# Another order for the last two experts of a streamed mixture-of-experts layer

### What does this kernel compute?

```python
logits = xf @ router_w + router_b
top_vals, top_idx = lax.top_k(logits, 4)
gate_w = softmax(top_vals)
combine = einsum('tk,tke->te', gate_w, one_hot(top_idx, 32))
for e in range(32):
    gu = xf @ w_gate_up[e] + b_gate_up[e]
    gate = minimum(gu[:, :1024], 7.0)
    up = clip(gu[:, 1024:], -7.0, 7.0)
    y = ((up + 1.0) * gate * sigmoid(1.702 * gate)) @ w_down[e] + b_down[e]
    moe = moe + combine[:, e:e + 1] * y
h = h + moe
```

### What was edited?

Expert 31's activations are transposed between chunks 1 and 2 of expert 30's down projection, and copied to a buffer of their own, the space of `gate`. The gather for a further round moves before chunk 3 of expert 30. The last step begins with chunk 0 of expert 31's down projection, which accumulates in bank 3 rather than 2; then follow both spreads of the step, the second into banks 0 and 1 rather than 6 and 7, the transposes of `gsel`, and chunks 1 to 3. The last chunk is loaded in two halves, and each half of its matmuls waits for its own.

```diff
+        last_actT = gate.rearrange("p (a b) -> p a b", a=4)
...
+            def load_last(e, s):
+
+                rows = dn[bass.ds(e, 1), 3].rearrange("e p n -> (e p) n")
+                sp.dma_start(slot(s)[:, 0:D], rows[:, 0:D]).then_inc(last_half, 16)
+                sp.dma_start(slot(s)[:, D:2 * D], rows[:, D:2 * D]).then_inc(slot_full[s], 16)
...
+                    elif end and j == BODY - 1:
+                        load_last(g * UNROLL + u, s)
...
+                take_actT(r * E + E - 2, actT)
+                take_selT(r * E + E - 1)
+                sigmoid(r * E + E - 1)
+                take_actT(r * E + E - 1, last_actT)
+                take_y(bank[2], r * PER_ROUND + (PRE + PER_ROUND - 4))
+                take_selT(r * E + E)
+                take_y(bank[3], r * PER_ROUND + (PRE + PER_ROUND))
...
-                add_expert(n, 1)
+                add_expert(n, 1, 0 if end == 3 else 6)
...
                 for c in range(4):
-                    q = u * EC + KT + c
-                    pe.wait_ge(slot_full[body_slot(q)], body_full(q, g, r))
-                    down(c, slot(body_slot(q)))
+                    if end == 2 and c == 2:
+                        transpose_act(n + 1)
+                    if end == 2 and c == 3:
+                        pe.wait_ge(sel_ready, r * (E // 2) + (E // 2 + 1))
+                        gather(0)
+                    down_chunk(c, g, r, u)
+
+            def last_step(n, g, r):
+
+                def chunk(c):
+                    q = (UNROLL - 1) * EC + KT + c
+                    s = body_slot(q)
+                    if c < 3:
+                        pe.wait_ge(slot_full[s], body_full(q, g, r))
+                        down(c, slot(s), last_actT, bank[3])
+                    else:
+                        def half(i):
+                            if i == 0:
+                                pe.wait_ge(last_half, 16 * (r + 1))
+                            else:
+                                pe.wait_ge(slot_full[s], body_full(q, g, r))
+                        down(c, slot(s), last_actT, bank[3], half)
+
+                pe.wait_ge(actT_sb, n + 1)
+                chunk(0)
+                pe.wait_ge(y_sb, n + 1)
+                pe.wait_ge(selT_sb, n + 1)
+                pe.wait_ge(add_sb, n * (2 * NT) + 1)
+                spread(0)
+                spread(1, 0)
+                pe.wait_ge(gsel_ready, n + 1)
+                transpose_gsel()
+                for c in range(1, 4):
+                    chunk(c)
```

More of the change, by code:

```diff
@@ L331, in build @@
         add_ps, add_sb = sem("add_ps"), sem("add_sb")
+        last_half = sem("last_down_half")
         def ret_bank(t, hd):
@@ L612, in sigmoid, with take_actT, take_y, expert_step @@
                 S.activation(sig, gate, ACT.Sigmoid, scale=ALPHA).then_inc(sig_sb, 1)
-            def expert_step(n, used, end=False):
+            def take_actT(n, dst):
                 act.wait_ge(actT_ps, n + 1)
-                S.copy(actT, four(bank[3][:])).then_inc(actT_sb, 1)
+                S.copy(dst, four(bank[3][:])).then_inc(actT_sb, 1)
+            def take_y(src, used):
+                act.wait_ge(chunk_used, used)
+                S.copy(y, src[:]).then_inc(y_sb, 1)
+            def expert_step(n, used):
+                take_actT(n, actT)
                 take_selT(n + 1)
[L619 to L622, removed]
+                sigmoid(n + 1)
+                take_y(bank[2], used)
             take_selT(0)
@@ L631, in _ @@
                         expert_step(r * E + g * UNROLL + u, r * PER_ROUND + g * BODY + (PRE + HEAD + (u + 1) * EC))
-                for u in range(UNROLL):
+                for u in range(UNROLL - 2):
                     e = (GROUPS - 1) * UNROLL + u
-                    expert_step(r * E + e, r * PER_ROUND + (PRE + min(HEAD + (e + 1) * EC, PER_ROUND)), end=(e == E - 1))
+                    expert_step(r * E + e, r * PER_ROUND + (PRE + HEAD + (e + 1) * EC))
+                take_actT(r * E + E - 2, actT)
[5 more added lines that the diff above has]
+                take_y(bank[3], r * PER_ROUND + (PRE + PER_ROUND))
         @block.vector
@@ L922, in activate, with add_expert @@
                 V.tensor_tensor(act_o, up, sig, ALU.mult).then_inc(act_sb, 1)
-            def add_expert(n, t):
+            def add_expert(n, t, b=6):
                 dve.wait_ge(add_ps, n * NT + (t + 1))
@@ L928, in add_expert @@
                     o = h[:, t, j * 512:(j + 1) * 512]
-                    V.tensor_tensor(o, o, bank[6 + j][:], ALU.add).then_inc(add_sb, 1)
+                    V.tensor_tensor(o, o, bank[b + j][:], ALU.add).then_inc(add_sb, 1)
             def expert_step(e, n, chain, used, u, end=0):
@@ L1242, in gather, with spread @@
                 ins.then_inc(xg_ps, 1)
-            def spread(t):
+            def spread(t, b=6):
                 for j in range(2):
                     r0 = CAP * j
-                    ins = T.matmul(bank[6 + j][:], selT[r0:r0 + CAP, t, :], y[r0:r0 + CAP, :], start=True, stop=True)
+                    ins = T.matmul(bank[b + j][:], selT[r0:r0 + CAP, t, :], y[r0:r0 + CAP, :], start=True, stop=True)
                 ins.then_inc(add_ps, 1)
@@ L1284, in xg_of, with transpose_act, down, down_chunk @@
                 return part[:, k % 4, c * CAP:(c + 1) * CAP]
-            def down(c, src):
+            def transpose_act(n):
+                pe.wait_ge(act_sb, n + 1)
+                for jj in range(2):
+                    for i in range(2):
+                        b = 2 * jj + i
+                        ins = T.transpose(bank[3][:, b * P:(b + 1) * P], act_o[:, 256 * jj + i:256 * jj + 256:2], ident)
+                ins.then_inc(actT_ps, 1)
+            def down(c, src, left=actT, o=bank[2], half=None):
                 for i in range(2):
+                    if half is not None:
+                        half(i)
                     for j in range(2):
-                        lhs = actT[:, 2 * (c % 2) + i, CAP * (c // 2):CAP * (c // 2 + 1)]
-                        ins = T.matmul(bank[2][CAP * j:CAP * (j + 1), :], lhs, src[:, i * D + j * 512:i * D + (j + 1) * 512],
+                        lhs = left[:, 2 * (c % 2) + i, CAP * (c // 2):CAP * (c // 2 + 1)]
+                        ins = T.matmul(o[CAP * j:CAP * (j + 1), :], lhs, src[:, i * D + j * 512:i * D + (j + 1) * 512],
                                        start=(c == 0 and i == 0), stop=(c == 3 and i == 1))
                 ins.then_inc(chunk_used, 1)
+            def down_chunk(c, g, r, u):
+                q = u * EC + KT + c
+                pe.wait_ge(slot_full[body_slot(q)], body_full(q, g, r))
+                down(c, slot(body_slot(q)))
             def expert_step(n, g, r, u, end=0):
@@ L1305, in expert_step @@
                 spread(0)
-                if end < 3:
-                    add_bias(n + 1)
-                    pe.wait_ge(xg_sb, n + 2)
+                add_bias(n + 1)
+                pe.wait_ge(xg_sb, n + 2)
                 for k in range(KT):
                     if k == 4:
[L1311 to L1316, removed]
+                        transpose_act(n)
                         pe.wait_ge(add_sb, n * (2 * NT) + 3)
@@ L1320, in expert_step @@
                         transpose_gsel()
-                        if end == 3:
-                            pe.wait_ge(sel_ready, r * (E // 2) + (E // 2 + 1))
-                            gather(0)
                         if end < 2:
                             pe.wait_ge(xg_sb, n + 3)
[L1326 to L1329, removed]
+                    c = u * EC + k
@@ L1330, in expert_step @@
+                    pe.wait_ge(slot_full[body_slot(c)], body_full(c, g, r))
+                    gate_up(k, slot(body_slot(c)), xg_of((u + 1) // 2, (u + 1) % 2, k))
                 pe.wait_ge(actT_sb, n + 1)
                 for c in range(4):
-                    q = u * EC + KT + c
-                    pe.wait_ge(slot_full[body_slot(q)], body_full(q, g, r))
-                    down(c, slot(body_slot(q)))
+                    if end == 2 and c == 2:
+                        transpose_act(n + 1)
@@ L1350, in _ @@
                         expert_step(r * E + g * UNROLL + u, g, r, u)
-                for u in range(UNROLL):
+                for u in range(UNROLL - 1):
                     expert_step(r * E + (GROUPS - 1) * UNROLL + u, GROUPS - 1, r, u, end=u)
+                last_step(r * E + (E - 1), GROUPS - 1, r)
+                pe.wait_ge(add_sb, r * (E * 2 * NT) + (E * 2 * NT + 1))
             pe.wait_ge(y_sb, rounds * E + 1)
```

### Where does the old version spend its time?

One profiled execution on the slowest core, in us unless ns is written; L12 is line 12 of the kernel. 1 busy time (PEld: TensorE's weight loads), 2 busy tenths in 40 slices (PEclk: granted clock), 3 DMA queues, 4 the chain that ended last, 5 costly groups with the idle time before them and its releaser, 6 DMA issues.

```text
span 1116.7 us, 13515 instructions
## 1 busy us (share of the span) xinstructions
PE 1023.4 (92%) x5135; PEld 393.1 (35%) x5135; DVE 285.3 (26%) x620; ACT 107.6 (10%) x217; POOL 30.3 (3%) x28
## 2 busy tenths in 40 slices
PE   7899998999999999999999999999999999999986
PEld 3664544333333333332223333333332233223322
DVE  2241444322322222222122221222222222122222
ACT  2031112000000000000000000000000000000000
POOL 1520100000000000000000000000000000000000
PEclk9989898999999999999999999999999999999999
DMA  9953165999999999999999999999999999999995
GB/s 299 388 231 114 38 264 187 423 421 421 421 422 421 422 421 422 422 422 421 421 422 422 422 421 422 422 422 422 422 421 422 422 422 421 422 423 421 422 421 223
DMA packets 64886, 425.43 MB, mean 381 GB/s; under 512 B 6848, under 2 KB 7872, under 8 KB 15488
## 3 DMA queue, kind: packets, MB, share of 16 engines
q1 hardware_dynamic: 64864, 425.13, 92.8%
HBM read 424.06 MB, written 1.05 MB: 381 GB/s over the span
## 4 chain that ended last, share of the span: by engine, by line
PE 43%; DMA 30%; SPq 20%; DVE 2%; issue 2%; ACT 1%; POOL 0%; DVEq 0%; POOLq 0%; ACTq 0%
DMA ring<-in_w_down 29%; PE bank L1278 18%; SPq L399 12%; SPq L402 7%; PE bank L1291 7%; PE bank L1016 3%; PE bank L1247 3%; PE bank L1171 3%; PE bank L1036 2%; PE bank L1240 2%; DMA area<-in_x_middle 1%; PE bank L1315 1%; PE bank L1271 1%; PE bank L1055 1%; PE bank L1252 0%
## 5 line engine op out<-in xcount | busy, mean ns | idle before, releaser
L1278 PE MATMUL bank<-ring,area 128*64 128x512 f32 x2048 | 458.9, 596 | 13.5 <-DMA ring<-in_w_gate_up 13.1
L1291 PE MATMUL bank<-ring,area 128*64 128x512 f32 x1024 | 242.2, 601 | 53.2 <-DMA ring<-in_w_down 53.2
L1278 PEld LDWEIGHTS bank<-ring,area 128*64 128x64 f32 x2048 | 136.6, 136 | 294.9 <-issue 223.1
L929 DVE TENSOR_TENSOR h<-h,bank 128x512 f32<-128x512 f32 x128 | 82.1, 683 | 261.4 <-PE bank L1247 261.4
L1291 PEld LDWEIGHTS bank<-ring,area 128*64 128x64 f32 x1024 | 66.5, 136 | 226.8 <-issue 116.6
L883 DVE TENSOR_TENSOR area<-bank,table 128x512 f32<-128x512 f32 x32 | 22.1, 691 | 219.1 <-PE bank L1240 217.7
L915 DVE TENSOR_SCALAR area<-bank 128x512 f32<-128x512 f32 x32 | 22.1, 692 | 218.9 <-PE bank L1278 218.9
L1247 PE MATMUL bank<-area 64*128 64x512 f32 x256 | 72.3, 641 | 2.2 <-ACT area L622 1.5
L1016 PE MATMUL bank<-ring,xT 128*128 128x512 f32 (+1 forms) x128 | 54.8, 568 | 7.7 <-DMA ring<-in_w_in 7.7
L1240 PEld LDWEIGHTS bank<-area 128*128 128x128 bf16 x792 | 45.5, 99 | 26.7 <-issue 25.1
L1240 PE MATMUL bank<-area 128*128 128x128 bf16 x792 | 51.2, 222 | 1.4 <-DVE area L868 1.4
(11 more groups left out here) (166 smaller groups left out, 388.5 us busy)
## 6 DMA issues: line engine op xcount, KB each, us to landing
ring<-in_w_gate_up SPq DMA_DIRECT2D x256, 1024.0 KB, 26.6
ring<-in_w_down SPq DMA_DIRECT2D x128, 1024.0 KB, 26.7
ring<-in_w_in SPq DMA_DIRECT2D x10, 1024.0 KB, 15.9
ring<-in_w_out SPq DMA_DIRECT2D x4, 1024.0 KB, 15.0
ring<-in_mixer_table SPq DMA_DIRECT2D x1, 1136.0 KB, 19.2
xT<-in_xT SPq DMA_DIRECT2D x2, 544.0 KB, 5.2
ring<-in_w_in SPq DMA_DIRECT2D x2, 512.0 KB, 6.2
h<-in_x SPq DMA_DIRECT2D x1, 1024.0 KB, 9.4
```

What stands on the lines that cost most here:

```text
L929: V.tensor_tensor(o, o, bank[6 + j][:], ALU.add).then_inc(add_sb, 1)
L1278: ins = T.matmul(bank[f][CAP * j:CAP * (j + 1), :], lhs, src[:, c0:c0 + 512], start=False, stop=(k == KT - 1))
L1291: ins = T.matmul(bank[2][CAP * j:CAP * (j + 1), :], lhs, src[:, i * D + j * 512:i * D + (j + 1) * 512], start=(c == 0 and i == 0), stop=(c ...
```

### How long did it take before?

| what | value |
|---|---|
| time, median of 3 runs | 1116.42 us (1114.17 to 1118.67) |
| the profiled execution: its time | 1118.61 us |
| the profiled execution: its span in the trace | 1116.7 us |
| PE busy | 1023.4 us, 92% |
| DVE, ACT, POOL busy | 26%, 10%, 3% |
| mean rate of loads over the span | 381 GB/s |
| rate in most slices of the expert loop | 421 to 423 GB/s |
| mean granted TensorE clock | 0.989 of full speed |

### Did it help?

About level: a run takes 0.24% less time than it did.

Over 20 executions each, the new kernel took 1114.13 us in the median (1111.12 to 1116.30) and the kernel before 1116.60 us (1113.81 to 1119.29). The ratio is 0.9976, 95% interval 0.9967 to 0.9985: faster by 0.24%, or 2.7 us (1.7 to 3.7). The span of the profiled execution fell from 1116.7 to 1112.7 us.

What follows compares the result with a forecast made beforehand. Weight loads bound the kernel almost to its end, then TensorE's backlog: from 1096.4, 1.8 + 2.0 + 0.4 + 5.3 is 9.5 us, ending near 1105.9 instead of 1109.1, 3.2 off 1116.4. Predicted 1113.3 us, range 1111.3 to 1116.0.

Steps and rivals of the forecast that it cites:

- The bound: At the kernel's end: TensorE's backlog sets the time; loads are practically over by 1102 to 1104 us.
- The sum: Expert 31's pieces from chunk 0 on: 9.5 us, last matmul ending near 1105.9 instead of 1109.1, 3.2 us off 1116.4.
- The stall of 0.70 us for the reuse of banks: Inside TensorE's backlog at the end: one stall of 0.70 us for the reuse of the spread banks.
- Expert 30 ends about 0.4 us later: Expert 30's down projection: 2.1 us of moved work against 1.7 us of idle time, so it ends at 1096.4.
- From there TensorE runs without a gap: From expert 30's end at 1096.4: chunk 0 (1.8), both spreads (about 2.0), transposes of gsel (0.4), three chunks (5.3), no idle.
- The halved load: Expert 31's last chunk: needed behind its loads, so halving the load gains nothing and costs nothing that ends last.
- the limit that the forecast named: At the end of the loads: a gain above 3.2 us was possible only down to the landing of the last chunk.
- The way to a slower end: Last chunk in two transfers: second half beginning near 1110 rather than 1105, about 1118.5 us; slower by over 0.5%: chance 0.03.

### Why the forecast of 3 us held, and which of its steps did not

**What the gain is.** The kernel became 0.24% faster, 2.7 us (1.7 to 3.7), because work of TensorE that stood behind the stream of weights was put into waits for that stream, and a wait on VectorE was taken out. In the traces the stretch from the copy of expert 30's `y` to the copy of expert 31's shrank from 13.13 to 9.91 us, by 3.22; the stretch in front of it, expert 30's down projection, stayed at 10.46 and 10.47 although 2.2 us of work were put into it.

**Its parts, shown by undoing and by doing them alone.** The early moves alone (transposes of activations and gather) shortened the last step by 1.34 us, the other banks alone by 0.78, and both together by 2.99. So 0.87 us appear only when both are done. Behind the first spread the transposes ran inside the wait for the adds. Moved away alone they leave it longer: the wait grew from 0.70 to 1.38 us, and from the first spread to the transposes of `gsel` it took 3.57 us in both kernels. With other banks alone, they still take their 0.7 us. Putting chunk 0 of expert 31 in front of the spreads added 0.23 us (one profile against one), and the halved last load nothing: with it loaded whole the last step took the same 9.91 us and the kernel 0.9972 (0.9961 to 0.9984) of the time before. 1.34, 0.78, 0.87 and 0.23 make the 3.22.

**The bound: right.** The forecast said that the end is TensorE's backlog behind the loads. With the transposes and the gather put back into the last step it grew by 2.38 us, and the kernel fell back to 0.9995 (0.9983 to 1.0007) of the time before.

**The sum: right, 3.2 us forecast, 3.22 in the trace, 2.7 timed.** The time came out at 1114.13 us against 1113.3 forecast (1116.4 less 3.2 is 1113.2), inside the range, and the timing's own interval of 1.7 to 3.7 us is too wide to test the sum; the trace does. It was made forwards, as the pieces from chunk 0 of expert 31 on: 9.5 us forecast, 9.57 measured (1095.69 to 1105.26). Summed so, it did not need to know which part pays for what. That these pieces began where they were forecast to begin was luck: two steps ahead of them missed and cancelled, as told below.

**The stall of 0.70 us for the reuse of banks: right as a row, too small as a price.** The forecast named it and did not use it in its sum. The row gave the idle time that the transposes left over. In the new kernel with the second spread in the old banks the same stall was 1.39 us, and the last step took 1.67 longer. The other 0.28 us came where the two groups of spread matmuls no longer ran in one row; why, no run isolates.

**"Expert 30 ends about 0.4 us later": missed.** It ended 10.47 us after its first down chunk began, against 10.46. The estimate set 2.1 us of moved work against 1.7 us of waits in front of the third and fourth chunks. Behind the start of the second chunk it came out so: from there to the copy of `y` it took 7.55 us before and 8.01 after, 0.46 more. But the wait in front of the second chunk, which the estimate left out, was 0.97 us in the profile before and 0.52 in the one after, and that gave it back. This wait is scatter of the loads: from the first chunk to the copy of `y` the three kernels without the moved work took 10.46 to 10.80 us, mean 10.68, the five with it 10.39 to 11.01, mean 10.67.

**"From there TensorE runs without a gap": wrong by 0.39 us.** Chunk 0 of expert 31 had not landed. This error and the one before cancel by luck: chunk 0 was forecast to start 10.8 us after expert 30's first down chunk and started at 10.81. The wait for the load is also why chunk 0 first is worth only 0.23 us and not the 0.76 us for which the copy of `y` had left TensorE idle: one wait is exchanged for another. Counted from the start of the copy of expert 30's `y`, TensorE went on after 0.34 us with chunk 0 first and after 0.72 with it behind the spreads, and the work behind took 9.57 and 9.42 us (0.72 less 0.34 less 0.15 is 0.23).

**The halved load, no gain and no cost: right.** TensorE has no idle time in front of the last chunk with halves or without. But the loads end closer to it than their rate suggests: the DMA share is down to 0.02 from 1102 to 1104 us, while the last half landed at 1103.1 us, 1.1 us before its matmuls began (1104.2). Loaded whole, the last chunk landed at 1102.3 us and its matmuls began at 1102.6. So the limit that the forecast named, the landing of the last chunk, was 0.3 us away with the chunk whole and 1.1 us with halves. By this estimate halves could pay once more work is moved ahead; no run tests it. The way to a slower end, a last half that lands near 1110 us, did not occur.

The Trainium skill, "Perfetto Trace Analysis", section "Optimization Strategy", says that where a kernel has regimes bound by different engines, interleaving them can help. This case agrees: the stretch bound by loads had TensorE idle for 0.47 and 1.22 us, the one behind it was bound by TensorE, and moving 2.2 us of work from the second to the first left the first within its scatter (10.39 to 11.01 us). On the banks, the Trainium skill, "PSUM — Partial Sum Buffer", section "PSUM bank collisions raise a hardware error", says that two engines on the same bank and quadrant at once are an error and are not held back by the chip. No run here shows such a collision. The wait for the adds keeps the two engines apart there, and keeps the second spread from overwriting sums that are not yet added; what the runs show is its price, 1.39 us, and that two free banks remove it.

### What carries over to other kernels?

In a kernel like this one, the end is the landing of the last chunk that TensorE waits for, plus the work behind it: look for what can be done in the waits ahead, and sum the pieces forwards instead of adding up idle times, since idle time in front of one instruction is what others have left of a wait. Before work is moved out of a stretch, ask which wait it was hiding; moving it pays only when that wait goes too. Where executions scatter by more than the effect, compare marks inside the traces that enclose the change alone, and check a part by undoing it and by doing it alone.

### What did the runs show of the hardware?

Two groups of four spread matmuls in a row took 1.91 us from the first start to the next operation's start (1097.56 to 1099.47); apart, each shows 1.13 us as a row. With the second group in the old banks, waiting for the adds, the same distance was 3.58 us (1097.88 to 1101.46), so a wait shown as 1.39 us cost 1.67, 0.28 us more. The Trainium skill, "TensorE: Matmul & The Clock Gate", section "Step-by-step: what each phase is for", says that the drain of a matmul overlaps the next one and that an isolated one can't hide it. The sign of the 0.28 us agrees with that and the size does not: the 128 cycles that the section gives for a drain are, as an estimate, 0.05 us at 2.4 GHz. What makes up the rest stays open.

With the stream at 422 GB/s in the loop, single 1 MB chunks did not land evenly. In the kernel before, TensorE waited for the load of each of expert 30's four down chunks, so their starts follow the landings; they are 2.91, 2.41 and 3.16 us apart. In eight profiles with the same loads ahead of it, the wait in front of expert 30's second down chunk was between 0.47 and 1.23 us.
